# Attention keys of the own tile from split weights, keys of the samples in four column tiles

## The edit

For `dk0` and `dk1` the float32 `blocks` are no longer computed. The own tile's keys become an item like a past tile, from split tokens and the split weights. The keys of the 32 samples are computed straight into rows with the 32 samples as the stationary operand: four matmuls per k, one for each head's 128 columns, write four column tiles of 32 PSUM partitions, so that a sample item is one 128x128 array (four heads by 32 samples) in place of 34x512; its squares, normalisation, rotary embedding and transpose shrink to that shape. The two halo tokens' attention keys are dropped. The weight split of the key group now begins with the step `weights`; the rests of `dk1` overwrite its weights, so `key_low` waits for the sample item. A pair now begins with the held ET item, the sample item and `blocks` of q; the own item comes after the third past tile. The loads, buffers, tables of cosines, the stored keys and the attention's shapes follow from that.

```diff
-    held = [("item", q - 2, ET)] if pair else []
-    order = [("blocks", k)] + held + [("blocks", q), past[0], keys[0], past[1], past[2], keys[1]]
+    order = [("weights", k), ("item", q - 2, ET), keys[1], ("blocks", q), past[0], past[1], past[2], keys[0]]
...
+def strips(g, t):
+    return g in (2, 4) and t == ET
+SPLIT_ITEMS = [n for n, (g, t) in enumerate(ITEMS) if t < OWN or (g in (2, 4) and t == OWN)]
+BLOCK_ORDER = [0] + [n for kind, n in STEPS if kind == "blocks" and n] + [len(GROUPS) + 1]
-HALVES = 2 * len(PAST_ITEMS)
+HALVES = 2 * len(SPLIT_ITEMS)
-EW = 2 * P + E
+EW = 2 * P + NS
...
+        def x_half(tile, half):
+            part = slice(half * HALF, (half + 1) * HALF)
+            return xo[:, part, E:QW] if tile == OWN else xt[:, tile, part, :]
...
             def project(n):
-                if tile >= OWN:
+                if strips(g, tile):
+                    w = blocks_of(GROUPS[g])
+                    landed(GROUPS[g])
+                    for k in range(KT):
+                        for m in range(4):
+                            last = mm(ps[32 * m:32 * (m + 1), n % 3, 0:P], ho[:, k, 0:NS], w[:, k, m, :], k == 0, k == KT - 1)
+                    last.then_inc(S["proj"], 1)
+                    return
+                if n not in SPLIT_ITEMS:
                     rows_of(g, tile, n % 3).then_inc(S["proj"], 1)
                     return
...
             def turn(n):
+                if strips(g, tile):
+                    pe.transpose(ps[:, 3 + j % 2, 0:P], src[:, 0:P], ident).then_inc(S["tr_done"], 1)
+                    return
...
             (ScalarE)
-                if kind == "blocks":
-                    if n in (2, 4):
-                        key_high(n, range(HALF))
+                if kind == "weights":
+                    key_high(n, range(KT))
+                elif kind == "blocks":
                     features_out(n)
-                    if n in (2, 4):
-                        key_high(n, range(HALF, KT))
...
             (VectorE)
             def key_low(g):
-                    dve.wait_ge(S["fm_done"], 2 * g + 2)
+                    dve.wait_ge(S["proj"], ITEMS_OF[g][0] + 1)
...
-                if kind == "blocks":
-                    if n in (3, 5):
-                        key_low(n - 1)
+                if kind == "weights":
+                    key_low(n)
```

More of the change, by code:

```diff
@@ L107 @@
 X_PARTS = (slice(0, 4), slice(4, NB), slice(NB, TILES))
-PAST_ITEMS = [n for n, (_, t) in enumerate(ITEMS) if t < OWN]
+def strips(g, t):
+    return g in (2, 4) and t == ET
+SPLIT_ITEMS = [n for n, (g, t) in enumerate(ITEMS) if t < OWN or (g in (2, 4) and t == OWN)]
+BLOCK_ORDER = [0] + [n for kind, n in STEPS if kind == "blocks" and n] + [len(GROUPS) + 1]
 HALF = KT // 2
 WARM_UP = 12
-HALVES = 2 * len(PAST_ITEMS)
+HALVES = 2 * len(SPLIT_ITEMS)
 X_RING = 3
@@ L129, in halves_until @@
 def halves_until(n):
-    i = PAST_ITEMS.index(n)
+    i = SPLIT_ITEMS.index(n)
     return 2 * i + (5 if n in ITEMS_OF[0] else 4)
@@ L164 @@
 for _n, _w in (("g_mix", 8), ("g_ffn", 8), ("g_ple", 8), ("g_dn", 2), ("lam", 4), ("dec_past", NB * HEADS), ("gq", P), ("gk", P),
-               ("cos", TILES * 64), ("sin", TILES * 64), ("ident", P), ("conv_w", 3 * 2 * FT), ("conv_b", 2 * FT),
+               ("cos", (TILES + 1) * 64), ("sin", (TILES + 1) * 64), ("ident", P), ("conv_w", 3 * 2 * FT), ("conv_b", 2 * FT),
                ("conv_init", 8 * FT), ("flag", 1), ("kd_own", HEADS), ("kd_halo", HEADS), ("kd_run", HEADS),
@@ L246, in kernel_program @@
         s_run = at("s_run", [P, HEADS, DV], a_at + 12 * HEADS * DV)
-        a_e = sb("a_e", [P, HEADS, 8])
-        a_c = sb("a_c", [P, HEADS, 8])
         gates_at = here()
@@ L257, in kernel_program @@
         part_t = sb("part_t", [P, NB, 8])
-        least = sb("least", [2, 4, 32])
-        sb("e_tail", [P, 2 * (KEYS - P) - 4 * EW - 8 * NB - P])
+        a_e = sb("a_e", [P, HEADS, 8])
+        a_c = sb("a_c", [P, HEADS, 8])
+        sb("e_tail", [P, KT * 512 - 2 * KT * P - 4 * EW - 8 * NB - 16 * HEADS])
         sq_half = at("sq_half", [P, KT // 2, QW], e_at)
@@ L286, in kernel_program @@
         st = sb("st", [P, 128])
+        least_at = here()
         inv_b = sb("inv_b", [P, 2, QW])
+        least = at("least", [2, 4, 32], least_at)
         ones = sb("ones", [P, P])
@@ L317, in kernel_program @@
         ident = c("ident")
-        cos = c("cos").rearrange("p (t n) -> p t n", t=TILES)
-        sin = c("sin").rearrange("p (t n) -> p t n", t=TILES)
+        cos = c("cos").rearrange("p (t n) -> p t n", t=TILES + 1)
+        sin = c("sin").rearrange("p (t n) -> p t n", t=TILES + 1)
         d_own = c("d_own").rearrange("p (h n) -> p h n", h=HEADS)
@@ L360, in edge @@
             engine.wait_ge(S[who + "_edge"], edges[who])
+        def x_half(tile, half):
+            part = slice(half * HALF, (half + 1) * HALF)
+            return xo[:, part, E:QW] if tile == OWN else xt[:, tile, part, :]
         def used_up(before):
             if before in (1, 3):
-                return [(S["fm_done"], 2 * before), (S["wl_done"], KT * (before + 1) // 2)]
+                read = (S["proj"], ITEMS_OF[2][0] + 1) if before == 3 else (S["fm_done"], 2)
+                return [read, (S["wl_done"], KT * (before + 1) // 2)]
             if before <= len(GROUPS):
                 group = before - 1
-                return [(S["fm_done"], 2 * before) if group % 2 else (S["proj"], ITEMS_OF[group][-1] + 1)]
+                return [(S["fm_done"], 2 * BLOCK_ORDER.index(group) + 2) if group % 2 else (S["proj"], ITEMS_OF[group][-1] + 1)]
             return [(S["unit_done"], before - len(GROUPS))]
@@ L429, in _ @@
                 quarter("dk0", j)
-            for j in range(4):
-                sp.wait_ge(S["proj"], LAST_RET - 2 + j)
-                quarter("dq0", j)
+            for j, n in enumerate(PAST_OF[0][4:6]):
+                sp.wait_ge(S["proj"], n + 1)
+                quarter("dq0", 2 * j)
+                sp.wait_ge(S["half_done"], SPLIT_ITEMS.index(n) + 2)
+                quarter("dq0", 2 * j + 1)
             for before in (3, 4):
@@ L440, in _ @@
                 if j >= 2:
-                    sp.wait_ge(S["half_done"], PAST_ITEMS.index(n) + 2)
+                    sp.wait_ge(S["half_done"], SPLIT_ITEMS.index(n) + 2)
                     quarter("dq1", j - 2)
@@ L483, in tile_low @@
                 hi, lo = x_ring[j % X_RING]
-                half, tile = j % 2, ITEMS[PAST_ITEMS[j // 2]][1]
+                half, tile = j % 2, ITEMS[SPLIT_ITEMS[j // 2]][1]
                 pool.wait_ge(S["xsh_done"], j + 1)
-                pool.tensor_tensor(lo[:, :, :], xt[:, tile, half * HALF:(half + 1) * HALF, :], hi[:, :, :].bitcast(F32),
-                                   ALU.subtract).then_inc(S["xsl_done"], 1)
+                pool.tensor_tensor(lo[:, :, :], x_half(tile, half), hi[:, :, :].bitcast(F32), ALU.subtract).then_inc(S["xsl_done"], 1)
             def keep(n):
@@ L493, in keep @@
                     pool.wait_ge(S["rope_done"], n + 1)
-                    dst = t["o_k"][0:E] if tile == ET else t["o_k"][E:QW]
-                    pool.dma_start(dst[:, (g // 2 - 1) * 512:g // 2 * 512], turned[0:rows(tile), RING[n] % 3, :]
-                                   ).then_inc(k_st[KEPT.index(n)], 16)
+                    if tile == ET:
+                        pool.dma_start(t["o_ke"][g // 2 - 1], turned[:, RING[n] % 3, 0:P]).then_inc(k_st[KEPT.index(n)], 16)
+                    else:
+                        pool.dma_start(t["o_k"][:, (g // 2 - 1) * 512:g // 2 * 512], turned[:, RING[n] % 3, :]
+                                       ).then_inc(k_st[KEPT.index(n)], 16)
             load_small(0)
@@ L514, in rope_table @@
                 both = [v.rearrange("p (s n) -> p s n", s=2) for v in (table[:, 0, :], table[:, 1, :], gain, crossed[:, j, :])]
-                pool.tensor_tensor(both[0], both[2], bc(cos[:, tile, :], 2), ALU.mult)
-                pool.tensor_tensor(both[1], both[3], bc(sin[:, tile, :], 2), ALU.mult).then_inc(S["tables_done"], 1)
+                at_pos = TILES if (which, tile) == ("k", ET) else tile
+                pool.tensor_tensor(both[0], both[2], bc(cos[:, at_pos, :], 2), ALU.mult)
+                pool.tensor_tensor(both[1], both[3], bc(sin[:, at_pos, :], 2), ALU.mult).then_inc(S["tables_done"], 1)
             tables, lows = list(rope), 2 * EARLY
@@ L520, in _ @@
                 if kind == "item":
-                    if n in PAST_ITEMS[EARLY - 1:]:
+                    if n in SPLIT_ITEMS[EARLY - 1:]:
                         until = halves_until(n)
@@ L637, in blocks @@
                     if f and m % 2 == 0:
-                        pe.wait_ge(S["fm_ev"], 2 * f - 1 + m // 2)
+                        pe.wait_ge(S["fm_ev"], 2 * BLOCK_ORDER.index(f) - 1 + m // 2)
                     for k in range(KT):
@@ L649, in rows_of @@
                 r = rows(tile)
-                pe.wait_ge(S["fm_ev"], 2 * f + 2)
```

(85 more changed lines are left out.)

## The program it belongs to

```python
h = rms_norm(x, lp['g_mix'])
z = h @ lp['w_in']
rq, rk, rv, rg, dq, dk, dv, ga, gb = jnp.split(z, SPLIT_IDX, axis=-1)
...
rk = (rope(rk.reshape(B, T, RET_HEADS, RET_DK), pos) * (RET_DK ** -0.5)).astype(jnp.float32)
...
dq = rope(rms_norm(dq.reshape(B, T, DA_HEADS, 2, DA_DK), lp['g_qn']), pos)
dk = rope(rms_norm(dk.reshape(B, T, DA_HEADS, 2, DA_DK), lp['g_kn']), pos)
```

## Baseline

| | before |
|---|---|
| median of 3 runs | 638.1 us (637.19 to 638.47) |
| profiled execution | 636.8 us; span of its slowest core 634.9 us |
| TensorE matmul busy | 627.6 us, 99% of the span |
| VectorE, ScalarE, GpSimd busy | 51%, 36%, 16% |
| granted TensorE clock | 0.998 to 1.0 on the eight cores |
| mean DMA rate | 163 GB/s |

### Profiler output for the unedited kernel

How to read it: one execution, slowest core, us unless ns; L and a number is a source line. 1 busy time by engine, 2 the same in 40 slices (tenths; PEclk the granted TensorE clock), 3 DMA queues, 4 the chain that set the end, 5 groups by cost and what they waited for, 6 DMA issues and landing times.

```text
span 634.9 us, 11119 instructions; the slowest of 8 cores (633.6 to 634.9 us)
## 1 busy us (share of the span) xinstructions
PE 627.6 (99%) x4478; PEld 579.1 (91%) x4478; DVE 326.6 (51%) x707; ACT 227.7 (36%) x611; POOL 104.0 (16%) x155
## 2 busy tenths in 40 slices
PE   8999999999999999999999999999999999999997
PEld 8888998899889888997888999999999999999997
DVE  5878858965897220058777711113322566553103
ACT  2663446565665431123434435211001333331012
POOL 0567303613460000110000000000001000001000
PEclk9999999999999999999999999999999999999999
DMA  8737204511647004745565320045899999988993
GB/s 241 212 139 191 74 2 117 139 34 29 160 133 210 33 1 130 238 130 156 176 199 156 112 67 1 3 118 165 254 284 283 270 289 285 284 242 263 285 304 115
DMA packets 19443, 103.50 MB, mean 163 GB/s; under 512 B 2242, under 2 KB 2786, under 8 KB 12096
## 3 DMA queue, kind: packets, MB, share of 16 engines
q1 hardware_dynamic: 17856, 96.39, 52.3%
q0 software_dynamic: 1536, 6.40, 3.0%
HBM read 99.87 MB, written 2.92 MB: 162 GB/s over the span
## 4 chain that ended last, share of the span: by engine, by line
PE 96%; DVE 2%; DMA 1%; ACT 0%; issue 0%; DVEq 0%
PE ps L588 92%; PE ps L691 2%; PE ps L653 1%; DMA xo<-in_x_e 1%; PE ps L829 0%; DVE x_lo L1609 0%; DVE e_own L1639 0%; DVE e_own L1622 0%; DVE st L1624 0%; PE ps L838 0%; ACT a_t L1237 0%; DVE a_low L1560 0%; DVE xr L1744 0%; DVE sq_own L1375 0%; DVE sq_half L1377 0%
## 5 line engine op out<-in xcount | busy, mean ns | idle before, releaser
L588 PE MATMUL ps<-ho,wbuf 128*128 128x136 f32 (+1 forms) x1024 | 130.7, 286 | 0.0
L588 PEld LDWEIGHTS ps<-ho,wbuf 128*128 128x128 f32 x1024 | 127.1, 189 | 2.5 <-issue 2.3
L588 PE MATMUL ps<-xn,wbuf 128*128 128x136 f32 x832 | 97.0, 279 | 0.0
L588 PEld LDWEIGHTS ps<-xn,wbuf 128*128 128x128 f32 x832 | 96.7, 190 | 0.0
L486 POOL TENSOR_TENSOR xs_lo<-xt,xs_hi 128x512 fp32r<-128x512 f32 x42 | 65.9, 1581 | 107.0 <-ACT xs_hi L1136 107.0
L588 PE MATMUL ps<-w_hi,xs_hi 128*128 128x512 f32 x168 | 68.0, 405 | 0.0
L588 PE MATMUL ps<-w_hi,xs_lo 128*128 128x512 f32 x168 | 66.0, 393 | 0.0
L588 PE MATMUL ps<-w_lo_dk,xs_hi 128*128 128x512 f32 x112 | 44.2, 395 | 0.0
L588 PE MATMUL ps<-hid,wbuf 128*128 128x136 f32 x352 | 40.9, 279 | 0.0
L588 PEld LDWEIGHTS ps<-hid,wbuf 128*128 128x128 f32 x352 | 40.8, 190 | 0.0
L588 PE MATMUL ps<-a_t,x_hi 128*128 128x272 f32 (+1 forms) x128 | 38.2, 298 | 0.3 <-DVE x_lo L1609 0.3
(11 more groups left out here) (265 smaller groups left out, 1064.3 us busy)
## 6 DMA issues: line engine op xcount, KB each, us to landing
wbuf<-in_w SPq DMA_DIRECT2D x55, 1024.0 KB, 6.5
wbuf<-in_w SPq DMA_DIRECT2D x32, 512.0 KB, 5.5
wbuf<-in_w SPq DMA_DIRECT2D x16, 704.0 KB, 5.8
xt<-in_x_past SPq DMA_DIRECT2D x7, 512.0 KB, 8.6
x_rows<-in_x_rows SPq DMA_DIRECT2D x7, 512.0 KB, 4.6
cst<-in_cst POOLq DMA_DIRECT2D x1, 1703.5 KB, 9.4
x_rows<-in_x_rows SPq DMA_DIRECT2D x1, 1024.0 KB, 7.9
cst<-in_cst SPq DMA_DIRECT2D x1, 768.0 KB, 6.4
```

The lines of the kernel that those rows point to most:

```text
L588: return pe.matmul(out, lhs, rhs, start=start, stop=stop)
```

## Expected

TensorE's order of work was taken to bound the kernel. Two groups at -2.7 us plus waits of 5.4 and 1.5 us gave +1.5 us, and some contention: 639.7 us predicted, range 636.0 to 643.0.

## On the chip

The kernel now needs 0.56% more time.

The changed kernel takes 641.97 us (median of 4 runs, 641.58 to 642.25) against 638.24 us of the kernel before: slower, ratio 1.0056, 95% interval 1.0038 to 1.0075, or about 3.7 us. The profiled execution has spans of 636.6 to 640.1 us on its eight cores, against 633.6 to 634.9 us. The granted TensorE clock, averaged over a span, is 0.991 to 0.995, where it was 0.998 to 1.0.

A forecast was written before the change was run, and what follows sets the result against it.

The forecast's parts named there:

- The work alone is less, 2.7 us per group: Per key group, without waits: 9.0 us of float32 blocks and about 1.2 us more go; a 5.5 us item and 2 us come.
- 64 column-tile instructions take an estimated 2 us: Added in each key group's sample item: four run side by side, starts about 0.03 us apart, so 64 make 2 us.
- `dk0` waits 5.4 us for the bank of the last retention tile: At dk0's sample item: bank freed when ScalarE's copy releases VectorE at 77.2, TensorE ready at about 71.8; 5.4 us of waiting.
- `dk1` waits 1.5 us for its bank: At dk1's sample item: the last past tile's bank is freed at about 134.7, against 133.2; 1.5 us of waiting.
- The sum +1.5 us: Both key groups, on TensorE's path: 2 x -2.7 + 5.4 + 1.5 = +1.5 us, and some contention by two more splits.
- The weight split still finishes under the query blocks: In the key groups: ScalarE and VectorE still finish the weight split under the query blocks; no wait was added for it.
- The other side: Column tiles at a quarter of a full pass, VectorE's dk0 lag 2 us shorter: 635.5 us; faster was given 0.22.

## Looking back

### Why the prediction was right in its direction and too low in its size

The main cause of the 3.7 us is a wait for a PSUM buffer. The float32 blocks had given VectorE and ScalarE time to finish the last retention tile, the last past tile of `rk`. With the blocks gone, TensorE reaches the sample item of `dk0` with that tile's bank still unread, waits 5.28 us, and then runs the column tiles at half its clock. With the sample item put into a free bank, and nothing else changed, the kernel took 635.8 us; with it put behind the query blocks it also took 635.8 us. Both are faster than the 638 us of the kernel before, while the change as made took 642.0 us.

- *The work alone is less, 2.7 us per group.* Right for `dk0`, a little too much for `dk1`. From the start of the `rq` blocks to the first `dk0` past tile the changed kernel takes 45.4 us; without the waits of 5.3 and 0.7 us and 2.3 us of slow clock that is 37.1 us, against 44.1 before: 7.0 us less, which is the 9.0 us of blocks less 2.0 us of column tiles. From the first `dk0` tile to the end of its last items the group is then 4.2 us longer, for the split item of the own tile less the transposes: together -2.8 us. For `dk1` the whole stretch from its first transposes to the end of the stage goes from 73.4 to 71.9 us with a wait of 0.75 in it: -2.3 us without the wait.
- *64 column-tile instructions take an estimated 2 us.* The size came out, 1.96 us at the full clock, but in part by luck. The estimate spread eight such instructions of 256 columns evenly, 0.03 us apart; in the trace before they start in two waves of four, at 312.24 and 312.48 us, so 0.06 us for each. The 128 columns of the change halve that: its waves start 0.11 us apart. 64 instructions of 136 columns over the full array took 7.58 us; scaled to 128 columns that is 7.1 us, so the four strips together run 3.6 times as fast. The Trainium skill, TensorEngine Tiling (Array Packing), section Overview, Theoretical Speedup, names up to four times for a small dimension of at most 32; this trace agrees within that bound.
- *`dk0` waits 5.4 us for the bank of the last retention tile.* Right in kind: 5.28 us, ended by ScalarE's copy as forecast, and 0.68 us for the held query item ahead of it, 6.0 us in all. The 0.6 us more are a longer lag: the copy was done 7.7 us after TensorE was through with that tile, where before it was 7.1 us (medians of the cores); why was not settled. That there would be a wait could be read from the trace before: the copy released VectorE at 77.2 us, while the blocks kept TensorE busy to 88 us, so the lag cost nothing there.
- *`dk1` waits 1.5 us for its bank.* Half right: 0.75 us, and not for that bank but for ScalarE's copy of a transposed tile, ahead of the sample item. The bank came free with the lag that was forecast, 3.2 us after TensorE was through with the last past tile, in both kernels. But one more set of transposes now stood ahead of the sample item, and with its own wait it filled the time: the bank was free at 141.00 us, and the column tiles began at 141.06 without a wait of their own.
- *The sum +1.5 us, from twice 2.7 us less work and waits of 5.4 and 1.5 us.* This is the step that failed, by what it left out: the clock. After the wait TensorE's granted clock was 0.50 for 3.6 us, the column tiles took 3.64 us and not 1.96, and the query blocks 8.11 us and not 7.6 (slowest core). With matmuls of ones run through the wait, the clock stayed at 1.00 and the stretch from the `rq` blocks to the first `dk0` tile fell from 45.4 to 43.1 us; so the clock cost 2.3 us there, 0.8 to 2.7 by core. (In the whole time of that run, 641.3 us, only 0.7 us of it showed; in the median of the core spans 1.6 us did.) The terms as the profiles show them are -2.8 and -2.3 us of work, 6.0 and 0.75 us of waits and 2.3 us of clock: +3.9 us, beside the measured 3.7. The Trainium skill, TensorE: Matmul & The Clock Gate, Part 1, says that "the default state is throttled, and activity releases the throttle"; this trace agrees: 0.50 behind the idle time, 1.00 where the same time was filled.
- *The weight split still finishes under the query blocks.* Right for the change as made: no wait stands ahead of the first past tile of `dk0` or `dk1`. Where the sample item came behind the query blocks, 1.0 us of such a wait appeared.
- *The other side: column tiles of 1 us a group and a lag 2 us shorter at `dk0` would give 635.5 us.* Neither condition held: the column tiles take 1.96 us, and the lag grew by 0.6 us. Taking the wait away by another bank gave about that time, 635.8 us.

### What to carry to other kernels

Work that is taken off a saturated engine may have been hiding the lag of the engines behind it: before pricing the removal, look in the trace for when the buffer that the next item reuses is released, and whether the removed stretch covered it. Here it turned a saving into a loss, and an item that needs nothing from its neighbour lost 5 us to the neighbour's buffer, which a free bank or another place in the order gives back. When a wait on TensorE is forecast, price the clock behind it too: here 2.3 us on top of 6.0.

### What the runs showed that was not expected

The granted clock fell in one run behind much less idle time than 5 us. With the sample item in a bank of its own TensorE waited 0.7 and 1.06 us, with transposes between, and still the granted clock fell to about half for some 3.5 us on four of the eight cores; on the other four, with the same waits to within 0.03 us, it stayed at 1.00. What set the four apart was not settled. With 0.7 us of wait and then 7.6 us of query blocks, as with the sample item behind them, the column tiles took 1.95 us on every core. So a short wait has an uncertain price of its own here: nothing, or 1.6 us.

VectorE's additions of 128x256 took 1.37 and 1.48 us in the changed kernel (the two at 74.31 and 75.60 us, shown with the result) while GpSimd split a tile, and 0.42 us without it, by the same instructions for the next tile:

```profile
73.96 2.84 POOL L497 TENSOR_TENSOR xs_lo<-xt,xs_hi 128x512 fp32r<-128x512 f32 x2 [5.11 <-ACT xs_hi L1171]
...
80.20 0.42 DVE L1518 TENSOR_TENSOR dkp<-dkp,rot 128x256 f32<-128x256 f32 x1
80.54 0.42 DVE L1519 TENSOR_TENSOR dkp<-dkp,rot 128x256 f32<-128x256 f32 x1
```

About 2 us of the lag that TensorE waited for are that slowdown. No run took it away, so this is read from the trace, not shown by an experiment.
